# Expert rows gathered as half rows on 128 partitions, and up weights of the looped experts loaded as whole matrices

### What is the reference?

```python
def hierarchical_moe(h, w_group, w_router, w_up1, w_up3, w_down):
    t = h.reshape(b * s, d)                       # 512 x 1024
    ...                                           # two experts of one group for each token
    y = jnp.zeros_like(t)
    for e in range(N_EXPERTS):                    # 32
        hid = jax.nn.silu(t @ w_up1[e]) * (t @ w_up3[e])    # 1024 x 512 each
        y = y + combine[:, e:e + 1] * (hid @ w_down[e])     # 512 x 1024
    return y.reshape(b, s, d)
```

### What does the change do?

Each token row in DRAM is written as two half rows of 512 elements (the columns are put in another order), and a gather fetches 128 half rows of 2 KB into 128 partitions where it fetched 64 rows of 4 KB into 64; slots 0 to 63 of the first half go to partitions 0 to 63, the second half to partitions 64 to 127. Four transposes of 128x128 replace eight of 64x128. In the loop, each up matrix is loaded by one DMA of 2 MB, 16 KB for each partition, after the whole up product of the block; PE waits once for both. The first three and the last two experts keep their loads by halves. Reading back the token rows at the end puts the columns in order again.

```diff
...
     put("dest", np.concatenate([p + P * np.arange(4)[None, :] + T * ch - NOWHERE for ch in range(2)], 1))
+    put("nohalf", 2 * NOWHERE + p // CAP)
     put("slot", p % CAP + CAP * np.array([[0, 1, 2, LAST, LAST + 1]]))
...
         eset_down = [(ring[:, 2, 0:2048], ring[:, 2, 2048:4096]), (S(6, 1), S(7, 1)), (S(2, 1), S(5, 1))]
-        hrow = [S(14, 1)[0:CAP, 0:D], S(14, 1)[0:CAP, D:2 * D], S(13, 1)[0:CAP, D:2 * D]]
+        hrow = [S(14, 1)[:, 512 * u:512 * u + 512] for u in range(NSET)]
+        by_halves = lambda a: a.rearrange("t (p g j) -> t g p j", g=2, j=4)
+        h2_halves = h2_dram.rearrange("t (g n) -> (t g) n", g=2)
         hgT = S(12, 1)[:, 0:512].rearrange("p (k s) -> p k s", k=KD)
...
         acc = x1
-        x1_rows = [S(i)[:, 0:D] for i in (0, 1, 15, 16)]
+        h2_rows = [S(i)[:, 0:D] for i in (0, 1, 15, 16)]
+        x1_rows = [S(i)[:, D:2 * D] for i in (0, 1, 15, 16)]
+        h2_by_column = [a.rearrange("t (g p j) -> t p g j", g=2, j=4) for a in h2_rows]
+        x1_by_column = [a.rearrange("t (p g j) -> t p g j", g=2, j=4) for a in x1_rows]
         route2 = ST[:, :, :].rearrange("p b n -> p (b n)")
...
+        def load_up(eng, u, e):
+            for i in range(2):
+                src = esrc[i][:, bass.ds(e, 1), :].rearrange("p a n -> p (a n)")
+                eng.dma_start(eset_up[u][i], src).then_inc(w_in_sem[u][0], 16)
         def down_in(u):
...
                 for u in range(NSET):
-                    sp.wait_ge(up_half, NSET * it + (u + 1))
-                    load_expert(sp, u, 0, NSET * it + (NSET + u))
                     sp.wait_ge(up_done, NSET * it + (u + 1))
-                    load_expert(sp, u, 1, NSET * it + (NSET + u))
+                    load_up(sp, u, NSET * it + (NSET + u))
                     sp.wait_ge(down_done, NSET * it + (u + 1))
...
             pool.wait_ge(merged_ready, KD)
-            nc.gpsimd.memset(S(14), 0.0)
-            nc.gpsimd.memset(S(13)[:, D:2 * D], 0.0).then_inc(zeroed, 1)
+            nc.gpsimd.memset(S(14), 0.0).then_inc(zeroed, 1)
             pool.wait_ge(zeroed, 1)
...
                 nc.gpsimd.indirect_dma_start(
-                    out=hrow[u], out_offset=None, in_=h2_dram, in_offset=bass.IndirectOffsetOnAxis(ap=index, axis=0),
-                    bounds_check=T - 1, oob_is_err=False).then_inc(hrow_in[u], 16)
+                    out=hrow[u], out_offset=None, in_=h2_halves, in_offset=bass.IndirectOffsetOnAxis(ap=index, axis=0),
+                    bounds_check=2 * T - 1, oob_is_err=False).then_inc(hrow_in[u], 16)
...
             for t in (2, 3):
-                nc.gpsimd.tensor_scalar(x1_rows[t], x1_rows[t], std2[:, t:t + 1], None, ALU.mult).then_inc(x1_back, 1)
+                nc.gpsimd.tensor_scalar(x1_by_column[t], h2_by_column[t], std2[:, t:t + 1], None, ALU.mult).then_inc(x1_back, 1)
             for t in range(2):
...
                     act.wait_ge(h2_moved, 16 * t)
-                link(A(h2tok[:, t % 2, :], x1[:, t, :], ACT.Copy, scale=V("rs", 8 + t)))
+                link(A(h2tok[:, t % 2, :].rearrange("t (g p j) -> t g p j", g=2, j=4), by_halves(x1[:, t, :]), ACT.Copy,
+                       scale=V("rs", 8 + t)))
                 act.dma_start(h2_dram[P * t:P * t + P, :], h2tok[:, t % 2, :]).then_inc(h2_moved, 16)
...
                 for k in range(KD):
-                    last = TS(hgT[:, k, :], ps[:, 0, CAP * k:CAP * k + CAP], V("A1", k), V("SH1", k), ALU.mult, ALU.add)
+                    at = P * (k % 4) + CAP * (k // 4)
+                    last = TS(hgT[:, k, :], ps[:, 0, at:at + CAP], V("A1", k), V("SH1", k), ALU.mult, ALU.add)
                 last.then_inc(hg_ready, 1)
...
             dve.wait_ge(table_done, 1)
-            CP(hrow[0][:, 512:1024], ps[CAP:2 * CAP, 0, :]).then_inc(rows_moved, 1)
+            CP(hrow[0][CAP:2 * CAP, :], ps[CAP:2 * CAP, 0, :]).then_inc(rows_moved, 1)
             dve.wait_ge(table_done, 2)
             second, where = rt[:, 300:300 + MAXB], rt[:, 360:360 + MAXB]
-            link(TS(where, ps[:, 3, 0:MAXB], float(NOWHERE), None, ALU.add))
-            link(TS(second, where, float(T), -float(T), ALU.is_ge, ALU.mult))
-            TT(idx_i[:, :], where[0:CAP], second[0:CAP], ALU.add).then_inc(table_ready, 1)
+            link(TS(where, ps[:, 3, 0:MAXB], 2.0, K("nohalf"), ALU.mult, ALU.add))
+            link(TS(second, where, float(2 * T), -float(2 * T), ALU.is_ge, ALU.mult))
+            TT(idx_i[:, :], where, second, ALU.add).then_inc(table_ready, 1)
...
                 for h in range(2):
-                    last = mm(ps[CAP * h:CAP * h + CAP, 0, :], picked[:, t, :], x1[:, t, 512 * h:512 * h + 512], start=(t == 0), stop=(t == NT - 1))
+                    last = mm(ps[CAP * h:CAP * h + CAP, 0, :], picked[:, t, :], by_halves(x1[:, t, :])[:, h], start=(t == 0), stop=(t == NT - 1))
             last.then_inc(table_done, 1)
...
-                hv = hrow[u].rearrange("p (q k) -> p k q", k=KD)
-                for k in range(KD):
-                    last = tr(ps[:, 0, CAP * k:CAP * k + CAP], hv[:, k, :], ident[0:CAP, 0:CAP])
+                hv = hrow[u].rearrange("s (p j) -> s j p", j=4)
+                for j in range(4):
+                    last = tr(ps[:, 0, P * j:P * j + P], hv[:, j, :], ident)
                 last.then_inc(hg_done, 1)
...
                                 send_back((u - 1) % NSET, t, BACK_BANK[t]).then_inc(back_done, 1)
-                        pe.wait_ge(w_in_sem[u][1], it * 32 + 32)
+                        if halves:
+                            pe.wait_ge(w_in_sem[u][1], 32 * halves)
                     for hf in range(2):
...
             for u in range(NSET):
-                expert(u, 0, u if u else None)
+                expert(u, 0, u if u else None, halves=1)
             pe.wait_ge(route_ready, 1)
...
                     expert(u, it + 1, NSET * it + (NSET + u))
-            expert(0, again + 1, NSET * again + NSET)
-            expert(1, again + 1, NSET * again + (NSET + 1), last=True)
+            expert(0, again + 1, NSET * again + NSET, halves=2)
+            expert(1, again + 1, NSET * again + (NSET + 1), last=True, halves=2)
             def carried_sums(t):
...
                 for h in range(2):
...
```

More of the change, by code:

```diff
@@ L59 @@
            ("strictU", 64), ("inclU", 64), ("eye", 64), ("lvlL", 6 * 64), ("lvlU", 6 * 64),
-           ("iota64", 64), ("m64", 8), ("blk18", MAXO), ("dest", 8), ("slot", NSET + E - LOOPED)]
+           ("iota64", 64), ("m64", 8), ("blk18", MAXO), ("dest", 8), ("slot", NSET + E - LOOPED), ("nohalf", 1)]
 CONST = {}
@@ L184, in build @@
         routf = sb("routf", [P, 16])
-        idx_i = sb("idx_i", [CAP, MAXB], I32)
-        idx_now = sb("idx_now", [CAP, NSET], I32)
+        idx_i = sb("idx_i", [P, MAXB], I32)
+        idx_now = sb("idx_now", [P, NSET], I32)
         nblk_i = sb("nblk_i", [1, 24], I32)
@@ L565, in _ @@
                         e = sp.value_load(nblk_i[0:1, bass.ds(NSET * it + 2 + u, 1)], min_val=0, max_val=E - 1)
-                        sp.wait_ge(up_half, NSET * it + (LOOPED + u + 1 - NSET))
-                        load_expert(sp, u, 0, e)
                         sp.wait_ge(up_done, NSET * it + (LOOPED + u + 1 - NSET))
-                        load_expert(sp, u, 1, e)
+                        load_up(sp, u, e)
                         sp.wait_ge(down_done, NSET * it + (LOOPED + u + 1 - NSET))
@@ L589, in _ @@
             for t in range(NT):
-                sp.dma_start(x1_rows[t], h2_dram[P * t:P * t + P, :]).then_inc(h2_moved, 16)
+                sp.dma_start(h2_rows[t], h2_dram[P * t:P * t + P, :]).then_inc(h2_moved, 16)
             for t in range(NT - 1):
@@ L1038, in _ @@
             act.wait_ge(table_done, 1)
-            A(hrow[0][:, 0:512], ps[0:CAP, 0, :], ACT.Copy).then_inc(rows_moved, 1)
+            A(hrow[0][0:CAP, :], ps[0:CAP, 0, :], ACT.Copy).then_inc(rows_moved, 1)
             act.wait_ge(route_ready, 1)
@@ L1068, in _ @@
                 if t < 2:
-                    A(x1_rows[t], x1_rows[t], ACT.Copy, scale=std2[:, t:t + 1]).then_inc(x1_ready, 1)
+                    A(x1_by_column[t], h2_by_column[t], ACT.Copy, scale=std2[:, t:t + 1]).then_inc(x1_ready, 1)
                 act.wait_ge(*((fin_sum, t + 1) if t in SUMMED_BY_PE else (fin_ss, t)))
@@ L2196, in send_back, with expert_up @@
                 return ins
-            def expert_up(u, it, before):
+            def expert_up(u, it, before, halves):
                 pe.wait_ge(hg_ready, NSET * it + (u + 1))
@@ L2250, in _, with expert @@
             last.then_inc(table_done, 1)
-            def expert(u, turn, before, last=False):
-                expert_up(u, turn, before)
+            def expert(u, turn, before, last=False, halves=None):
+                expert_up(u, turn, before, halves)
                 if before is None:
```

### What does the profiler show before the change?

The page is one execution under the profiler, slowest core; times in us unless marked ns, Lnnn a source line. Parts: engine busy times, 40 slices in busy tenths (PEclk is TensorE's granted clock), DMA queues, the critical chain, the costliest instruction groups (busy, mean ns, idle before and its releaser), DMA issues.

```text
span 1095.7 us, 18202 instructions
## 1 busy us (share of the span) xinstructions
PE 1028.6 (94%) x7403; PEld 591.1 (54%) x7403; DVE 665.0 (61%) x1131; ACT 326.2 (30%) x500; POOL 167.4 (15%) x220
## 2 busy tenths in 40 slices
PE   3999999999999999999998999999999999889895
PEld 1588588755557677768884444444334333333332
DVE  2478768444457443238347777777776665666666
ACT  4342462366652223365351111111111101110114
POOL 0100000322220011264500200000000000001003
PEclk9999999999999999999999999999999999999998
DMA  9676303205320004243439999999999999999994
GB/s 342 245 242 217 136 28 127 77 13 180 115 77 2 3 4 157 72 155 123 172 122 407 376 396 401 400 402 399 407 404 408 404 404 395 405 396 402 411 423 196
DMA packets 67732, 275.22 MB, mean 251 GB/s; under 512 B 7742, under 2 KB 17256, under 8 KB 43098
## 3 DMA queue, kind: packets, MB, share of 16 engines
q1 hardware_dynamic: 62976, 263.84, 62.4%
q10 hardware_dynamic: 2218, 6.52, 1.6%
q0 software_dynamic: 2480, 4.01, 1.3%
HBM read 274.26 MB, written 4.21 MB: 254 GB/s over the span
## 4 chain that ended last, share of the span: by engine, by line
PE 45%; SPq 25%; DVE 13%; DMA 7%; ACT 5%; issue 3%; POOL 1%; DVEq 0%; ACTq 0%
SPq L476 17%; PE ps L2211 8%; SPq L480 5%; PE ps L2230 4%; PE ps L1878 3%; DMA ring<-in_w_in 3%; DMA arena<-in_w_up 2%; SPq L484 2%; PE ps L2195 2%; PE ps L1859 2%; DMA arena<-in_w_mod 2%; PE ps L1867 2%; PE ps L1979 2%; PE ps L1860 1%; PE ps L1861 1%
## 5 line engine op out<-in xcount | busy, mean ns | idle before, releaser
L1544 DVE TENSOR_TENSOR arena<-arena,ps 128x1024 f32<-128x1024 f32 x124 | 145.5, 1215 | 52.9 <-PE ps L2195 52.9
L2211 PE MATMUL ps<-arena 128*64 128x512 f32 x672 | 152.9, 596 | 12.0 <-DMA arena<-in_w_up 11.2
L2211 PEld LDWEIGHTS ps<-arena 128*64 128x64 f32 x672 | 47.5, 137 | 105.5 <-issue 99.8
L1054 ACT ACTIVATE results<-ps,ST 64x512 fp32r<-64x512 f32 x64 | 43.8, 685 | 182.8 <-PE ps L2230 182.4
L2211 PE MATMUL ps<-ring,arena 128*64 128x512 f32 x352 | 79.9, 597 | 6.9 <-DMA ring<-in_w_up 5.5
L1047 ACT ACTIVATE arena<-ps 128x256 f32<-128x256 f32 x32 | 12.3, 385 | 234.7 <-PE ps L2211 234.7
L1720 PE MATMUL ps<-h_upper,w_upper 128*128 128x512 f32 (+1 forms) x184 | 73.7, 401 | 4.8 <-POOL h_lower_first L604 4.6
L2230 PE MATMUL ps<-arena 128*64 128x512 f32 x336 | 76.7, 598 | 1.3 <-DMA arena<-in_w_down 1.3
L1554 DVE SCALAR_TENSOR_TENSOR results<-ps,ST,results 64x512 fp32r<-64x512 f32 x64 | 48.0, 749 | 47.4 <-ACT results L1054 46.9
L2195 PE MATMUL ps<-results,back 128*128 128x512 f32 x248 | 73.7, 419 | 0.0
L1722 PE MATMUL ps<-h_upper,w_lower 128*128 128x512 f32 (+1 forms) x184 | 72.1, 392 | 0.0
(11 more groups left out here) (424 smaller groups left out, 1866.7 us busy)
## 6 DMA issues: line engine op xcount, KB each, us to landing
arena<-in_w_up SPq DMA_DIRECT2D x84, 1024.0 KB, 28.1
ring<-in_w_up SPq DMA_DIRECT2D x44, 1024.0 KB, 27.7
ring<-in_w_down SPq DMA_DIRECT2D x11, 2048.0 KB, 32.4
arena<-in_w_down SPq DMA_DIRECT2D x11, 2048.0 KB, 31.4
arena<-in_w_down SPq DMA_DIRECT2D x20, 1024.0 KB, 27.2
ring<-in_w_mod SPq DMA_DIRECT2D x6, 2048.0 KB, 9.1
arena<-in_w_mod SPq DMA_DIRECT2D x6, 2048.0 KB, 9.5
ring<-in_w_in SPq DMA_DIRECT2D x6, 2048.0 KB, 8.4
```

What stands on the lines that cost most here:

```text
L1544: TT(two_banks(acc[:, t, :]), two_banks(acc[:, t, :]), ps[:, BACK_BANK[t]:BACK_BANK[t] + 2, :], ALU.add).then_inc(back_added, 1)
L2211: last = mm(ps[64 * hf:64 * hf + 64, UP_BANK, :].rearrange("p (m n) -> p m n", m=2), hgT[:, k, :], up_pair(u, k)[:, :, 256 * hf:256 * hf + ...
```

### How fast was the old version?

| | before |
|---|---|
| median of 3 runs | 1099.11 us |
| span of the profiled execution | 1095.7 us |
| PE busy | 1028.6 us (94%) |
| DVE busy | 665.0 us (61%) |
| queue of SyncE, moved | 263.84 MB in 62976 packets |
| software queue of GpSimd (gathers), moved | 4.01 MB in 2480 packets |

### What did the forecast say?

The prediction took the DMA engines, streaming expert weights, to bound the kernel where the change acts. Its terms, -10 - 3 + 3.5 + 3, about -6.5 us, gave 1092.5 us, 8 in 10 between 1082 and 1104.

### Faster or slower?

Run time went down by 1.4%.

| | before | after |
|---|---|---|
| median | 1099.40 us (1097.51 to 1099.91, 4 runs) | 1083.56 us (1080.92 to 1084.02, 4 runs) |
| ratio of the times | | 0.9856, 95% interval 0.9842 to 0.987 |
| span of the profiled execution | 1095.7 us | 1081.5 us |

The page after: the busy shares of PE and DMA and the rate, in 40 slices of 27.0 us, and the DMA queues with packets, MB and share of 16 engines.

A forecast was written before the change was run, and what follows sets the result against it.

The forecast's parts named there:

- Bound by the weight stream: From about 600 us on, DMA engines bound the kernel: DMA share about 1.0, PE waits for the streamed experts' weights.
- somewhat under half of the loss beside gathers vanishes, -10 us: Weight stream beside gathers: of some 23 us lost, half rows on twice as many partitions return somewhat under half, -10 us.
- 16 KB rows, -3 us: Looped up-weight loads: 16 KB rows halve the packets of two thirds of the bytes, 1% credited on those, -3 us.
- Later loads at the end, +3 us: Last experts: the looped one ahead starts 4.9 us later, only when wholly loaded; some 2 us caught up, +3 us.
- Later loads at the start of the loop, +3.5 us: First freed set: loads wait for the whole up product, the queue has just run dry, everything behind shifts, +3.5 us.
- packets double, so nothing returns: Beside gathers: loss belongs to the gather's packets, which double; late costs stay, about 1106 us; slower by over 0.2%: 0.26.

### Why was the prediction right in its direction and wrong in its size?

The main cause of the 15.8 us: the gathered rows, which were all written to partitions below 64, are now written half below and half above. While the 4 KB rows went to partitions 0 to 31 beside a saturated weight stream, 8 KB weight packets took 427 ns beside a gather and 316 elsewhere, and the stream ran at 401 GB/s on average instead of the 424 between gathers. Shown by one pair of runs: whole 4 KB rows in 64 places on partitions 0 to 63, every other place filled, took 1096.8 us, and the same rows on partitions 32 to 95 took 1080.9, against 1099.4 before.

- "Bound by the weight stream": right. The DMA share was about 1.0 from 600 us on, and the 15.5 us of PE's waits that fell, of 24.1, are nearly the whole gain.
- The term "somewhat under half of the loss beside gathers vanishes, -10 us" is the step that failed. The place was right and the size wrong: with the half rows as the only change the kernel took 1081.3 us, 17.8 less. The forecast's only reason was that half rows go to twice as many partitions, 2 KB to each. But neither is needed: whole 4 KB rows in as many partitions as before end the loss when they lie on both sides of partition 64. Half rows in the old 64 partitions left the time at 1099.7, filled rows spread over every other one of the 64 at 1096.8. On both sides, gather packets take 162 ns in place of 213 and weight packets beside them 317 to 321 in place of 427, where 314 is what they take elsewhere. The Trainium skill (SBUF — State Buffer, section "Door 1: The DMA port swizzle") says that partitions 0 to 63 are reached by DMA through eight of sixteen ports and partitions 64 to 127 by the other eight, with +32 staying on the same port. The three placements agree with that; the ports themselves stand in no trace here.
- The trace before already showed it. Between gathers the rate was 424 GB/s, and the rate counts the gather's own bytes; a gather without contention would leave it there. The loss to be had was all of (424 - 401)/424 of 435 us, some 23 us, not a part. Not all of it came: with the half rows alone the rate was 420, and (420 - 401)/420 of 435 us is 19.7, against the 17.8 measured.
- "16 KB rows, -3 us": about right for the stream, none of it in the time. With the contention gone, 8 KB of a long row take 308 ns and of a short one 315, 424 against 420 GB/s, some 4 us over 435 us. But the same edit starts the loads later. So whole loads cost about as much as they bring or more: alone, with the old gather, they took 1102.7 us against 1099.1, and without them the half rows took 1081.3 against 1083.6.
- "Later loads at the end, +3 us": right. From the end of the weight stream to the end of the execution there are 20.4 us with whole loads, with the new gather and with the old, and 17.4 without.
- "Later loads at the start of the loop, +3.5 us": the gap was there, its size partly luck. The DMA engines were idle for 3.9 us, but some 1.7 of it came from an up product that ran in part at half the clock; with the whole loads alone they were idle for 0.4.
- The rival "packets double, so nothing returns" was wrong already in its premise. The gathers' queue has 2480 packets before and after: two half rows of 2 KB go out as one packet of 4 KB.
- The sum with the measured terms, -17.8 - 4 + 3.9 + 3, about -15, meets the measured -15.8 within the spread of the runs (1080.9 to 1084.0).

### What carries over to other kernels?

A small transfer beside a saturated stream can cost more than its bytes by where it lands: here 129 KB of rows for each gather (4.01 MB in 31), all below partition 64, cost some 0.6 us each that a better place gave back (17.8 to 18.5 us over 31). Look at the rate in windows of a few microseconds, with and without the small transfer; the gap between the two is about the prize (23 us by this estimate, 17.8 to 18.5 measured), and the cheapest cure was to lay the destination across partition 64, with the size and the number of the rows unchanged. A longer row that is loaded later has to earn back the start that it gives up; here 2% on the packet did not.

### What did the runs show of the hardware that was not expected?

- An indirect DMA of 64 rows into partitions 0 to 63 beside a saturated stream slowed 8 KB weight packets bound for all 128 partitions from 316 to 427 ns on average, 71% of them by more than a tenth; into partitions 32 to 95 it slowed them from 314 to 317.
- 128 half rows of 2 KB made as many packets as 64 rows of 4 KB (2480 in 31 gathers), nearly all the data in packets of 4096 bytes (964, and 28 of 2052). Slots without a token move no row but still make packets: before, 978 packets of 4096 bytes for the filled slots and 1502 of 4 bytes, more than the 1006 empty slots. They take some 9 to 13 ns each (after, most have 8 bytes).
- Eight float32 products of a 128x128 tile with a 128x64 selection took 4.03 us, where eight transposes of 64x128 took 1.09 and four of 128x128 took 0.75.
- In the profiled execution after, PE waited 2.01 us for VectorE ahead of the first up product, and from 604 to 606 us its granted clock was 0.50, the level of 1.2 GHz; the product took 8.78 us instead of 7.09.
